# Inverse square roots of an encoder step on GpSimd (add, then pow) instead of ScalarE's Sqrt and VectorE's reciprocal

## The diff under test

ScalarE's Sqrt and VectorE's reciprocal go, in the eight groups, the four layer norms and the norm of v. GpSimd forms the same value in two operations on one column: a tensor_scalar that adds EPS (for the groups it also multiplies by 1/256), and a tensor_tensor with ALU.pow whose exponent is a column of -0.5. ScalarE then needs no Sqrt table, and the dummy operation that loaded it ahead of each layer norm goes too. The GpSimd operations are put at given places of its list. In the feed-forward layers GpSimd no longer runs ahead in the last block, and at the layer norms its fourth split comes after the inverse.

```diff
+    def invert_rms(g):
+        col = slice(g, g + 1)
+        pool.wait_ge(S["sum_sq"], g + 1)
+        pool.tensor_scalar(m.rms[:, col], m.msum[:, col], 1.0 / GW, EPS, ALU.mult, ALU.add).then_inc(S["rms_shifted"], 1)
+        pool.wait_ge(S["rms_shifted"], g + 1)
+        pool.tensor_tensor(m.inv_rms[:, col], m.rms[:, col], m.minus_half[:, :], ALU.pow).then_inc(S["rms_inverted"], 1)
+
+    def invert_deviation(n):
+        pool.wait_ge(S["stats_aggr"], n + 1)
+        pool.tensor_scalar(m.dev[:, :], m.mv2[:, 1:2], EPS, None, ALU.add).then_inc(S["ln_shifted"], 1)
+        pool.wait_ge(S["ln_shifted"], n + 1)
+        pool.tensor_tensor(m.rstd[:, :], m.dev[:, :], m.minus_half[:, :], ALU.pow).then_inc(S["ln_rstd"], 1)
...
             pool.wait_ge(S["hst_decayed"], g - 1)
             state_in(g)
+            invert_rms(g - 2)
         weights.upto(GU * g + GU - 1)
     weights.upto(U_OUT + 2 + LEAD)
+    invert_rms(GROUPS - 2)
     state_out(GROUPS - 2)
+    weights.upto(U_OUT + 10)
+    invert_rms(GROUPS - 1)
     weights.upto(U_OUT + 15)
...
     def hidden_squared(layer, u0):
         for b, (kind, c) in enumerate(FFN_BLOCKS):
-            weights.upto(u0 + 8 * b + 7 + LEAD)
+            weights.upto(u0 + 8 * b + 7 + (LEAD if b < 7 else 0))
...
+    weights.upto(U_FFN0 + 2)
+    invert_deviation(0)
     weights.upto(U_FFN0 + 3)
     residual_input(0)
     hidden_squared(0, U_FFN0)
+    weights.upto(U_V + 2)
+    invert_deviation(1)
+    weights.upto(U_V + 3)
     residual_input(1)
     pool.wait_ge(S["cm_rows_in"], 16)
     at = slice(HALF, CMW)
+    weights.upto(U_U + 3)
+    pool.wait_ge(S["v_aggr"], 1)
+    pool.tensor_scalar(m.vmean[:, 1:2], m.vmean[:, 1:2], EPS, None, ALU.add).then_inc(S["v_shifted"], 1)
+    pool.wait_ge(S["v_shifted"], 1)
+    pool.tensor_tensor(m.vrstd[:, :], m.vmean[:, 1:2], m.minus_half[:, :], ALU.pow).then_inc(S["v_rstd"], 1)
     weights.upto(U_U + 5)
...
+    weights.upto(U_FFN1 + 2)
+    invert_deviation(2)
     weights.upto(U_FFN1 + 3)
...
     pool.dma_start(A["v_rows"], m.v[:, :]).then_inc(S["v_out"], 16)
+    invert_deviation(3)
...
-    def rms(g):
-        act.wait_ge(S["sum_sq"], g + 1)
-        f(m.rms[:, g:g + 1], m.msum[:, g:g + 1], ACT.Sqrt, bias=m.eps[:, :], scale=1.0 / GW).then_inc(S["rms_ready"], 1)
...
-    def layer_norm(n, last):
-        weights.upto(last + LEAD - 1)
-        f(m.table_load[:, :], m.eps[:, :], ACT.Sqrt)
-        weights.upto(last + LEAD)
-        act.wait_ge(S["stats_aggr"], n + 1)
-        f(m.dev[:, :], m.mv2[:, 1:2], ACT.Sqrt, bias=m.eps[:, :]).then_inc(S["ln_dev"], 1)
...
     def scale(g):
-        dve.wait_ge(S["rms_ready"], g + 1)
-        dve.reciprocal(m.inv_rms[:, g:g + 1], m.rms[:, g:g + 1]).then_inc(S["rms_inverted"], 1)
         dve.wait_ge(S["rms_inverted"], g + 1)
```

More of the change, by code:

```diff
@@ L90 @@
         y_done y_off y_diag y_ready tail_out xtok_in
-        gated squared sum_sq rms_ready rms_inverted normed y_turned yt_hi yt_lo
-        res_ready stats stats_aggr ln_dev ln_rstd xhat_ready x_turned_ln xt_hi xt_f xt_lo xprev_step xprev_ready
+        gated squared sum_sq rms_shifted rms_inverted normed y_turned yt_hi yt_lo
+        res_ready stats stats_aggr ln_shifted ln_rstd xhat_ready x_turned_ln xt_hi xt_f xt_lo xprev_step xprev_ready
         hid_relu hq_ready hid_turned hid_hi hid_lo
-        v_gelu v_stat v_aggr v_dev v_rstd v_scaled v_ready v_normed_pool v_scaled_pool v_ready_pool v_out
+        v_gelu v_stat v_aggr v_shifted v_rstd v_scaled v_ready v_normed_pool v_scaled_pool v_ready_pool v_out
         bias_in picks bias_hi bias_ready spatial_done u_gelu uv_ready uv_turned uv_hi uv_lo
@@ L153, in __init__ @@
         self.after_r = put("after_r", [P, P], F32R)
-        constants = put("constants", [P, 2])
-        self.eps, self.table_load = constants[:, 0:1], constants[:, 1:2]
+        self.minus_half = put("minus_half", [P, 1])
         self.conv_w = put("conv_w", [P, TILES, TAPS + 1])
@@ L331, in pool_program @@
     pool.memset(m.ones[:, :], 1.0).then_inc(S["consts"], 1)
-    pool.memset(m.eps[:, :], EPS).then_inc(S["consts"], 1)
+    pool.memset(m.minus_half[:, :], -0.5).then_inc(S["consts"], 1)
     pool.memset(m.raw[:, :, 0:HALO], 0.0).then_inc(S["raw_zero"], 1)
@@ L897, in scalar_program @@
         if more:
-            if g > 1:
-                rms(g - 2)
             silu(n)
@@ L914, in scalar_program @@
     square_y(GROUPS - 1)
-    rms(GROUPS - 1)
     weights.upto(U_OUT + 9 + LEAD)
     round_y(GROUPS - 1)
-    def layer_norm(n, last):
-        weights.upto(last + LEAD - 1)
-        f(m.table_load[:, :], m.eps[:, :], ACT.Sqrt)
-        weights.upto(last + LEAD)
-        act.wait_ge(S["stats_aggr"], n + 1)
-        f(m.dev[:, :], m.mv2[:, 1:2], ACT.Sqrt, bias=m.eps[:, :]).then_inc(S["ln_dev"], 1)
     def round_normed(n, last):
@@ L965, in ffn @@
                 round_hidden(layer, 3, first + MID)
-    layer_norm(0, U_FFN0 - 1)
+    weights.upto(U_FFN0 - 1 + LEAD)
     round_normed(0, U_FFN0 - 1)
     ffn(0, U_FFN0)
-    layer_norm(1, U_V - 1)
+    weights.upto(U_V - 1 + LEAD)
     round_normed(1, U_V - 1)
@@ L975, in scalar_program @@
         f(m.v[:, bank_cols(q)], m.ps[:, q, :], ACT.Gelu_apprx_tanh).then_inc(S["v_gelu"], 1)
-    weights.upto(U_U + LEAD)
-    act.wait_ge(S["v_aggr"], 1)
-    f(m.dev[:, :], m.vmean[:, 1:2], ACT.Sqrt, bias=m.eps[:, :]).then_inc(S["v_dev"], 1)
     def round_uv(h):
@@ L991, in scalar_program @@
         round_uv(h)
-    layer_norm(2, U_FFN1 - 1)
+    weights.upto(U_FFN1 - 1 + LEAD)
     round_normed(2, U_FFN1 - 1)
     ffn(1, U_FFN1)
-    layer_norm(3, UNITS - 1)
+    weights.upto(UNITS - 1)
 def vector_program(dve, m, A):
@@ L1220, in layer_norm @@
         dve.bn_aggr(m.mv2[:, :], m.st[:, 0:2].rearrange("p a b -> p (a b)")).then_inc(S["stats_aggr"], 1)
-        dve.wait_ge(S["ln_dev"], n + 1)
-        dve.reciprocal(m.rstd[:, :], m.dev[:, :]).then_inc(S["ln_rstd"], 1)
         dve.wait_ge(S["ln_rstd"], n + 1)
@@ L1280, in vector_program @@
     dve.wait_ge(S["v_aggr"], 1)
-    dve.wait_ge(S["v_dev"], 1)
-    dve.reciprocal(m.vrstd[:, :], m.dev[:, :]).then_inc(S["v_rstd"], 1)
     dve.wait_ge(S["v_rstd"], 1)
```

## What the kernel has to compute

```python
# Mamba-2 mixer, 8 groups of 256 columns
gg = g.reshape(b, L, SSD_GROUPS, SSD_D_INNER // SSD_GROUPS)
gg = gg * lax.rsqrt(jnp.mean(jnp.square(gg), axis=-1, keepdims=True) + LN_EPS)
normed = (gg.reshape(b, L, SSD_D_INNER) * norm_w).astype(x.dtype)
return normed @ w_out, conv_new, hT.astype(h0.dtype)

# after each mixer and each feed-forward layer (four times), and on v in the gated MLP
def layer_norm(x, g, b):
    mu = jnp.mean(xf, axis=-1, keepdims=True)
    var = jnp.mean(jnp.square(xf - mu), axis=-1, keepdims=True)
    return ((xf - mu) * lax.rsqrt(var + LN_EPS) * g + b).astype(x.dtype)

x = layer_norm(DN_ALPHA * x + mix, ln1_g[i], ln1_b[i])
x = layer_norm(DN_ALPHA * x + sq_relu_ffn(x, ffn_w1[i], ffn_w2[i]), ln2_g[i], ln2_b[i])
```

## Where the time went without the edit

| | before |
|---|---|
| times of 3 runs, us | 603.6, 606.08, 606.16 (median 606.08) |
| span of the profiled execution, slowest core, us | 616.8 (cores 598.4 to 616.8) |
| TensorE matmul busy, us | 564.3 (91%) |
| VectorE busy, us | 520.9 (84%) |
| ScalarE busy, us | 376.7 (61%) |
| GpSimd busy, us | 213.4 (35%) |
| chain that ended last | TensorE 46%, VectorE 31%, issue 9%, ScalarE 9% |

### Its profile

The page is one execution under the profiler, slowest core; times in us unless marked ns, Lnnn a source line. Parts: engine busy times, 40 slices in busy tenths (PEclk is TensorE's granted clock), DMA queues, the critical chain, the costliest instruction groups (busy, mean ns, idle before and its releaser), DMA issues.

```text
span 616.8 us, 7495 instructions; the slowest of 8 cores (598.4 to 616.8 us)
## 1 busy us (share of the span) xinstructions
PE 564.3 (91%) x2584; PEld 465.9 (76%) x2584; DVE 520.9 (84%) x710; ACT 376.7 (61%) x483; POOL 213.4 (35%) x169
## 2 busy tenths in 40 slices
PE   7789999898989898777799999989999989989994
PEld 5578888787878787556678888866777868878883
DVE  4387889898989898988899987869799978898885
ACT  5474364554545646464577677757776767767671
POOL 1125542515151616535824510062380061411010
PEclk9987999999999999988888888899889988898898
DMA  7897243434242433574699999995988998989952
GB/s 195 280 314 274 68 146 83 148 103 138 85 155 75 147 118 105 171 287 146 219 321 369 305 331 334 330 291 142 323 298 273 328 321 279 343 243 321 353 212 103
DMA packets 39191, 139.91 MB, mean 227 GB/s; under 512 B 5306, under 2 KB 5562, under 8 KB 38386
## 3 DMA queue, kind: packets, MB, share of 16 engines
q1 hardware_dynamic: 37922, 134.14, 65.6%
q0 software_dynamic: 1232, 5.29, 2.5%
HBM read 136.75 MB, written 2.67 MB: 226 GB/s over the span
## 4 chain that ended last, share of the span: by engine, by line
PE 46%; DVE 31%; issue 9%; ACT 9%; SPq 2%; DMA 2%; ACTq 0%; DVEq 0%
PE ps L519 40%; DVE acc L1042 9%; DVE wl L1004 8%; DVE raw L1035 2%; PE ps L475 2%; DVE acc L1039 2%; DMA wraw<-wstream 2%; ACT wh L790 2%; DVE xhat L1228 2%; ACT L854 1%; ACT L839 1%; PE ps L693 1%; DVE hf L1079 1%; ACT raw L814 1%; PE ps L574 1%
## 5 line engine op out<-in xcount | busy, mean ns | idle before, releaser
L790 ACT ACTIVATE wh<-wraw 128x1024 fp32r<-128x1024 f32 x239 | 250.5, 1059 | 74.2 <-PE ps L519 64.4
L1004 DVE TENSOR_TENSOR wl<-wraw,wh 128x1024 fp32r<-128x1024 f32 x200 | 259.7, 1337 | 33.2 <-ACT wh L790 31.2
L356 POOL TENSOR_TENSOR wl<-wraw,wh 128x1024 fp32r<-128x1024 f32 x39 | 96.6, 2489 | 145.2 <-ACT wh L790 145.1
L475 PE MATMUL ps<-xs,wh 128*128 128x512 f32 x384 | 125.5, 409 | 5.8 <-ACT raw L818 2.4
L475 PEld LDWEIGHTS ps<-xs,wh 128*128 128x128 f32 x384 | 73.6, 196 | 23.7 <-issue 4.0
L475 PE MATMUL ps<-xs,wl 128*128 128x512 f32 x192 | 77.2, 402 | 0.0
L519 PE MATMUL ps<-wh,kh 128*128 128x512 f32 x192 | 68.2, 428 | 8.5 <-DVE wl L1004 6.9
L1042 DVE SCALAR_TENSOR_TENSOR acc<-raw,conv_w,acc 128x512 f32<-128x512 f32 (+1 forms) x96 | 66.8, 696 | 3.4
L519 PE MATMUL ps<-wh,nh 128*128 128x512 f32 x192 | 68.3, 440 | 1.3 <-DVE wl L1004 1.1
L519 PE MATMUL ps<-wl,kh 128*128 128x512 f32 x192 | 66.5, 419 | 0.0
L519 PE MATMUL ps<-wh,kl 128*128 128x512 f32 x192 | 66.4, 419 | 0.0
(11 more groups left out here) (178 smaller groups left out, 764.3 us busy)
## 6 DMA issues: line engine op xcount, KB each, us to landing
wraw<-wstream SPq DMA_DIRECT2D x240, 512.0 KB, 7.0
xr<-x SPq DMA_DIRECT2D x8, 256.0 KB, 8.3
ln_rows<-ln_rows SPq DMA_DIRECT2D x2, 1024.0 KB, 9.0
cm_rows<-cm_rows SPq DMA_DIRECT2D x1, 2048.0 KB, 12.8
ln_rows<-ln_rows POOLq DMA_DIRECT2D x2, 1024.0 KB, 8.5
h<-ssm_in POOLq DMA_DIRECT2D x8, 128.0 KB, 3.0
out_ssm_out<-hf POOLq DMA_DIRECT2D x8, 128.0 KB, 2.4
out_v_rows<-v POOLq DMA_DIRECT2D x1, 1024.0 KB, 4.2
```

The source lines that it names most:

```text
L356: pool.tensor_tensor(m.wl[:, u % SLOTS], m.wraw[:, u % RAWS], m.wh[:, u % SLOTS], ALU.subtract).then_inc(S["w_lo_pool"], 1)
L475: last = mm(m.ps[:, b, :], w[:, s, at], x[:, k, :], start=(k, n) == (0, 0), stop=(k, n) == (KT - 1, 2))
L790: f(m.wh[:, u % SLOTS], m.wraw[:, u % RAWS], ACT.Copy).then_inc(S["w_hi"], 1)
L1004: tt(m.wl[:, u % SLOTS], m.wraw[:, u % RAWS], m.wh[:, u % SLOTS], ALU.subtract).then_inc(S["w_lo"], 1)
```

## Measured

Run time went up by 2.1%.

| | before | after |
|---|---|---|
| median time, us | 606.08 | 618.48 |
| ratio | | 1.0208 (95% interval 1.0173 to 1.0243) |
| profiled execution: its time, span of the slowest core, us | no time of its own, 616.8 | 618.48, 616.7 |
| ScalarE busy, us | 376.7 | 358.0 |
| GpSimd busy, us | 213.4 | 238.9 |

The kernel became slower by 12.4 us, by the medians, and by 2.1% by the ratio.

A forecast was written before the change was run, and what follows sets the result against it. VectorE was taken to bound the group stage, with one idle stretch of 2.31 us in about 29 us. The terms 4.8 - 1.5 + 1.8 - 1 + 0.2 gave +4.3 us, for 610.5 us, range 604.5 to 617.

The forecast's parts named there:

- The pair can't start before the transfers are issued, and costs 0.5 to 1.2 us: Groups: the pair stands behind GpSimd's transfers, not before 207.85, and takes 0.5 to 1.2 us; 0.8 us per group.
- The split behind the pair blocks VectorE as before: Groups: GpSimd's weight split follows the pair at once and holds up VectorE's scaling of y, 2.50 us before the change.
- The clock stays as before: Whole kernel: the sum of +4.3 us was made with the clock as before, so no term for it.
- The layer norms cost 0.8, 0.5 and 0.5 us: First three layer norms: the pair waits for three of GpSimd's four weight splits; +0.8, +0.5 and +0.5 us, together +1.8.
- The tail of the groups gives back 1.5 us: End of the groups: GpSimd is free there, so the pair and the missing table load give back about 1.5 us.
- The norm of v gives back 1 us and the end costs 0.2 us: Norm of v and end of the kernel: about 1 us given back at the first, +0.2 us at the second.
- The removed table load lies behind nothing that VectorE needs: Group stage: ScalarE's removed table load lies behind nothing VectorE needs; no gain was counted for it in the six groups.

## Review

### Why the prediction was right in its direction and wrong in its size

The main cause of the loss is the place of the pair in GpSimd's list. In a group it stands behind 5.4 us of masks, which start 0.4 us ahead of the sum of squares, and 1.2 us of transfers, so VectorE starts its scaling 0.93 us later, TensorE waits 2.64 instead of 1.78 us, and its clock then falls: a group takes 30.95 us instead of 29.02. With the pair moved ahead of the masks, and nothing else changed, a group took 27.7 us and the kernel 600.9 us, 1.0% faster than before, where the changed kernel was 2.1% slower. The second part of the loss is what stayed with the groups alone put back, 0.8%. Most of it lies in the layer norms: with these alone put back the kernel took 614.9 us, 3.6 us less than the changed kernel by the medians, though the intervals of the two ratios overlap (1.3 to 1.9% and 1.7 to 2.4%).

- *The pair can't start before the transfers are issued, and costs 0.5 to 1.2 us.* Right: it starts 0.08 us behind them and takes 0.87 us, 0.57 of it pow. With ten small matmuls put into TensorE's wait to keep its clock up, a group in which no split held VectorE's `hf` took 29.90 us, 0.88 more than before.
- *The split behind the pair blocks VectorE as before.* Right: the scaling took 2.42 us, where it took 2.50. The Trainium skill (SBUF — State Buffer, "SBUF: two separate sides") states that VectorE and GpSimd share one pair of ports as an exclusive lock, for whole instructions. The traces agree: of two operations that start within 0.01 us of each other, one waits for the other. `hf`, VectorE's operation on the decayed state, took 2.66 us beside a split of 2.38 us, and 0.42 us beside one of 2.67 us.
- *The clock stays as before.* This step failed, and it carried the largest part of the miss. Over the 6.5 us behind the scaling the granted clock was 0.54 to 0.78 instead of 1.00, in all 32 groups looked at (groups 3 to 6 on eight cores). TensorE is busy for 28.3 of the 31.0 us of such a group, all but this one wait, so a lower clock lengthens the group. Where no split held `hf`, that costs 1.05 us for a group: 30.95 us against 29.90 with the small matmuls in the wait. Its size depends on a race as well: 6 of 32 groups of before had already lost 1.0 us to a split that held VectorE, and such groups lose almost nothing more to the clock (30.96 us against 30.93). With them the mean period of before is 29.21 us ((26 x 29.02 + 6 x 30.03) / 32), and six groups cost 6 x (30.95 - 29.21) = 10.4 us, where the prediction counted 0.8 us for each, 4.8 us. (The five periods from group 2 to group 7, added up as they are, differ by 8.7 us in the mean of the cores.)
- *The layer norms cost 0.8, 0.5 and 0.5 us.* The mechanism was right, the size too small: the last normalised piece came 1.50, 1.42 and 1.12 us later, 4.0 us together instead of 1.8 (by the means of the cores 3.5 us, as the first norm scatters from 3.1 to 5.5 us before). Waiting for the third split was counted; that the pair's 0.9 us comes on top of it, and that the fourth split then holds the first piece again, was not summed. With the groups alone put back the kernel still took 611.4 us, 0.8% over before.
- *The tail of the groups gives back 1.5 us.* Right at the first place: from the sum of squares to the scaling it took 0.96 instead of 2.31 us. In all it was more. From the masks of the last group to the last piece of the first layer norm, in means of eight cores, the stretch grew by 0.3 us (74.9 to 75.2), though the longer group (1.7) and 0.8 us of the layer norm lie in it: 2.2 us given back. Against the kernel with the groups alone put back, whose layer norm has the pair as well, it shrank by 1.6 us (76.8 to 75.2), though a group longer by 1.9 lies in it: 3.5 us. So some 3 us were given back there; what the second half of that is was not taken apart.
- *The norm of v gives back 1 us and the end costs 0.2 us.* The end cost 0.44 us. The norm of v was not put back alone. In the traces its first scaled piece comes 2.9 us behind the aggregate instead of 2.0 us, later and not earlier, and the stretch up to the aggregate of the third layer norm still goes from 55.7 to 55.2 us (means of eight cores; 54.9 to 56.7 on the single cores before). That is 0.5 us given back, by something other than an earlier inverse.
- *The removed table load lies behind nothing that VectorE needs.* With the Sqrt operations it took 18.7 us of busy time from ScalarE (376.7 to 358.0 us). In the changed kernel VectorE waits for GpSimd in the groups and not for ScalarE, so it buys nothing there. With the pair ahead of the masks the groups gained 1.3 us each against before, and VectorE waits for neither; no run separates the table load's share of that.

The terms as the traces give them are 10.4 + 4.0 + 0.4 - 3 - 0.5 = 11.3 us; 12.4 us were measured. The agreement is rough. The tail is known to 1 us only, and the stretch ahead of the masks of group 2, which the change hardly touches, was 1.9 us longer in the profile after (82.5 and 84.3 us in the mean, 79.5 to 87.0 over the cores).

### What to carry to other kernels

Before moving a small operation to an idle engine, read that engine's list at the moment the result is wanted: an engine that is 35% busy can be occupied exactly there, and its place in the list weighs more than its own cost (27.7 against 30.95 us for a group with the same two operations). When a change lengthens a wait of TensorE, look at the granted clock of the stretch behind it in a neighbouring case; the delay may be paid twice. Where two engines' operations become ready within 0.01 us of each other, the order is a race, and a period has two values (29.02 and 30.03 us in the kernel before).

### What was not expected of the hardware

- A wait of TensorE of 1.78 us left the granted clock at 1.00, one of 2.64 us was followed by 3.3 us at a mean of 0.52; a wait of 2.24 us went both ways on the same core, two groups apart, and so did one of 1.92 us in the first normalised group of the changed kernel (0.74 over 6.5 us on four of the cores, 1.00 on the other four). The length of the wait alone does not decide it.
- Losses of the clock and of the ports are not additive: 1.05 us and 1.0 us alone, and 1.05 us together in ten of twelve groups. With the low clock TensorE no longer waits for `raw`, ScalarE's copy of projected columns, for which it waits 0.28 or 1.3 us with the full one. The other two groups had the clock at 0.54 and took 32.5 us.
- pow on one column on GpSimd took 0.57 us and multiply 0.19 us; the one-column add ahead of it took 0.18 us, and 1.08 us in the group shown with the pair ahead of the masks, where VectorE was in a split of its own.
